# Four delta-rule chunks per PSUM bank, with whole-bank elementwise operations

### Which function is being tuned?

```python
decay = jnp.where(incl, jnp.exp(jnp.where(incl, diff, 0.0)), 0.0)
kb = k * beta[..., None]
vb = v * beta[..., None]
m = jnp.where(strict, jnp.einsum('bnhid,bnhjd->bnhij', kb, k) * decay, 0.0)
rhs = jnp.concatenate([vb, kb * jnp.exp(gc)[..., None]], axis=-1)
sol = lax.linalg.triangular_solve(m + eye, rhs, left_side=True, lower=True, unit_diagonal=True)
u, w = sol[..., :dv], sol[..., dv:]
attn = jnp.einsum('bnhid,bnhjd->bnhij', q, k) * decay
...
def step(s, xs):
    u_i, w_i, qg_i, attn_i, kd_i, gl_i = xs
    v_new = u_i - jnp.einsum('bhck,bhkv->bhcv', w_i, s)
    o_i = jnp.einsum('bhck,bhkv->bhcv', qg_i, s) + jnp.einsum('bhij,bhjv->bhiv', attn_i, v_new)
    s = s * gl_i[..., None, None] + jnp.einsum('bhck,bhcv->bhkv', kd_i, v_new)
    return s, o_i
...
o = rmsnorm(o, dn_norm_w) * jax.nn.silu(zf)
```

### What does the change do?

`psq4` hands out one whole bank for the four chunks of a step, and the next step takes the next of the four banks. The scratch tiles of the four chunks become neighbours, so operations that have no per-chunk scalar are done once for 512 columns in place of four times for 128: both Exps, the product with q k, the copies and additions of the squaring loop, the scaling by -1, Ln and Exp of the norm (four columns at once), and the last product. Matmuls, transposes, the state update and operations with a scalar per chunk stay as they were.

```diff
--- before.py
+++ after.py
@@ -876,7 +876,8 @@
                                      zs=zs[:, a:a + 128],
                                      dst=V(OAB[:, hd, lo + a:lo + a + 128], "OAB%d_%d" % (hd, t0))))
                     ci += 1
-                self.delta_group(l, hd, ctxs, S, side)
+                self.delta_group(l, hd, ctxs, S, side, zs_all=zs[:, 0:512],
+                                 dst_all=V(OAB[:, hd, lo:lo + 512], "OAB%d_%d" % (hd, t0)))
         self.scr_off = so
 
     def delta_chunk(self, l, p, hd, ci, C, smp, qn, kn, vs, zs, S, oab_dst):
@@ -1019,7 +1020,13 @@
         self.stt(oab_dst, po[:, 0:C], cp[:, cb + 168:cb + 169], zs, ALU.mult, ALU.mult)
         self.scr_off = so
 
-    def delta_group(self, l, hd, ctxs, S, side=()):
+    def psq4(self):
+        b = self.q4_i = (getattr(self, "q4_i", -1) + 1) % 4
+        key = "pss%d" % b
+        bank = V(self.t["pss"][b][:, :], key)
+        return bank, [V(self.t["pss"][b][:, q * 128:(q + 1) * 128], key) for q in range(4)]
+
+    def delta_group(self, l, hd, ctxs, S, side=(), zs_all=None, dst_all=None):
         t = self.t
         cp = t["cp"]
         cm = t["cm"]
@@ -1027,22 +1034,29 @@
         cb = l * CPL
         so = self.scr_off
         C = 128
+        nc4 = len(ctxs)
+        assert nc4 == 4
         mU = cm[:, CM_MU:CM_MU + C]
         pL = cm[:, CM_PL:CM_PL + C]
         idn = cm[:, CM_ID:CM_ID + C]
+        allb = {}
+        for nm in ("kbg", "kd", "vb", "gcb", "eT", "eL", "Nt", "Pt", "N2", "Nt2", "Pt2"):
+            a = self.scr(128 * nc4)
+            allb[nm] = a
+            for c, cx in enumerate(ctxs):
+                cx[nm] = V(a.ap[:, c * 128:(c + 1) * 128], (a.key[c],))
         for cx in ctxs:
             ci = cx["ci"]
             col = lambda q, ci=ci: V(COLS[:, ci, q * 4 + hd:q * 4 + hd + 1], "cols%d" % ci)
             cx["c"] = [col(q) for q in range(7)]
-            for nm in ("kbg", "kd", "vb", "gcb", "eT", "eL", "Nt", "Pt", "N2", "Nt2", "Pt2"):
-                cx[nm] = self.scr(128)
             cx["nwT"] = cx["Nt2"]
             cx["vn"] = cx["N2"]
             cx["osb"] = cx["Pt2"]
             cx["junk"] = cx["Nt"]
-        ssall = self.scr(8 * len(ctxs))
+        ssall = self.scr(8 * nc4)
         for ii, cx in enumerate(ctxs):
             cx["ss"] = ssall[:, ii * 8:(ii + 1) * 8]
+        ss4 = V(ssall.ap.rearrange("p (c e) -> p c e", e=8)[:, :, 0], ssall.key)
         side = list(side)
 
         def sidestep(k=1):
@@ -1050,75 +1064,76 @@
                 if side:
                     side.pop(0)()
         sidestep(4)
-        for cx in ctxs:
-            cx["pk"] = self.pssm(); self.tr(cx["pk"], cx["kn"], 128)
-        for cx in ctxs:
-            cx["pv"] = self.pssm(); self.tr(cx["pv"], cx["vs"], 128)
-        for cx in ctxs:
+        bk, qk_ = self.psq4()
+        for c, cx in enumerate(ctxs):
+            self.tr(qk_[c], cx["kn"], 128)
+        bv, qv_ = self.psq4()
+        for c, cx in enumerate(ctxs):
+            self.tr(qv_[c], cx["vs"], 128)
+        for c, cx in enumerate(ctxs):
             gc, beta, nbeta, egc, bge, edl, egl = cx["c"]
-            self.act(cx["kbg"], cx["pk"], AF.Copy, scale=bge)
-            self.act(cx["kd"], cx["pk"], AF.Copy, scale=edl)
-            self.ts("dve", cx["vb"], cx["pv"], beta, ALU.mult)
+            self.act(cx["kbg"], qk_[c], AF.Copy, scale=bge)
+            self.act(cx["kd"], qk_[c], AF.Copy, scale=edl)
+            self.ts("dve", cx["vb"], qv_[c], beta, ALU.mult)
             self.ts("dve", cx["gcb"], t["ones32"], gc, ALU.mult)
         sidestep()
-        for cx in ctxs:
-            cx["pg"] = self.pssm(); self.tr(cx["pg"], cx["gcb"], 128)
-        for cx in ctxs:
+        bg, qg_ = self.psq4()
+        for c, cx in enumerate(ctxs):
+            self.tr(qg_[c], cx["gcb"], 128)
+        for c, cx in enumerate(ctxs):
             gc = cx["c"][0]
-            self.stt(cx["eT"], cx["pg"], gc, mU, ALU.subtract, ALU.add)
-            self.stt(cx["eL"], cx["pg"], gc, pL, ALU.subtract, ALU.add)
-        for cx in ctxs:
-            self.act(cx["eT"], cx["eT"], AF.Exp)
-            self.act(cx["eL"], cx["eL"], AF.Exp, scale=-1.0)
+            self.stt(cx["eT"], qg_[c], gc, mU, ALU.subtract, ALU.add)
+            self.stt(cx["eL"], qg_[c], gc, pL, ALU.subtract, ALU.add)
+        self.act(allb["eT"], allb["eT"], AF.Exp)
+        self.act(allb["eL"], allb["eL"], AF.Exp, scale=-1.0)
         sidestep()
-        for cx in ctxs:
-            cx["pkk"] = self.pssm(); self.mm(cx["pkk"], cx["kn"], cx["kn"])
-        for cx in ctxs:
-            cx["pqk"] = self.pssm(); self.mm(cx["pqk"], cx["kn"], cx["qn"])
-        for cx in ctxs:
-            self.stt(cx["eL"], cx["pkk"], cx["c"][2], cx["eL"], ALU.mult, ALU.mult)
+        bkk, qkk = self.psq4()
+        for c, cx in enumerate(ctxs):
+            self.mm(qkk[c], cx["kn"], cx["kn"])
+        bqk, qqk = self.psq4()
+        for c, cx in enumerate(ctxs):
+            self.mm(qqk[c], cx["kn"], cx["qn"])
+        for c, cx in enumerate(ctxs):
+            self.stt(cx["eL"], qkk[c], cx["c"][2], cx["eL"], ALU.mult, ALU.mult)
             cx["N"] = cx["eL"]
-        for cx in ctxs:
-            self.tt("dve", cx["eT"], cx["pqk"], cx["eT"], ALU.mult)
             cx["attnT"] = cx["eT"]
+        self.tt("dve", allb["eT"], bqk, allb["eT"], ALU.mult)
         sidestep()
-        for cx in ctxs:
-            cx["pn"] = self.pssm(); self.tr(cx["pn"], cx["N"], 128)
-        for cx in ctxs:
-            self.cp("act", cx["Nt"], cx["pn"])
-            self.tt("dve", cx["Pt"], cx["pn"], idn, ALU.add)
+        bn, qn_ = self.psq4()
+        for c, cx in enumerate(ctxs):
+            self.tr(qn_[c], cx["N"], 128)
+        self.cp("act", allb["Nt"], bn)
+        for c, cx in enumerate(ctxs):
+            self.tt("dve", cx["Pt"], qn_[c], idn, ALU.add)
         L = 7
-        for cx in ctxs:
-            cx["cur"] = (cx["N"], cx["Nt"], cx["Pt"])
-            cx["alt"] = (cx["N2"], cx["Nt2"], cx["Pt2"])
+        cur = ("eL", "Nt", "Pt")
+        alt = ("N2", "Nt2", "Pt2")
         for k in range(1, L):
             sidestep()
-            for cx in ctxs:
-                Nc, Ntc, Ptc = cx["cur"]
-                cx["p1"] = self.pssm(); self.mm(cx["p1"], Ntc, Nc)
-            for cx in ctxs:
-                self.cp("act", cx["alt"][0], cx["p1"])
-            for cx in ctxs:
-                Nc, Ntc, Ptc = cx["cur"]
-                cx["p3"] = self.pssm(); self.mm(cx["p3"], cx["alt"][0], Ptc)
+            b1, q1 = self.psq4()
+            for c, cx in enumerate(ctxs):
+                self.mm(q1[c], cx[cur[1]], cx[cur[0]])
+            self.cp("act", allb[alt[0]], b1)
+            b3, q3 = self.psq4()
+            for c, cx in enumerate(ctxs):
+                self.mm(q3[c], cx[alt[0]], cx[cur[2]])
             if k < L - 1:
-                for cx in ctxs:
-                    cx["p2"] = self.pssm(); self.tr(cx["p2"], cx["alt"][0], 128)
-                for cx in ctxs:
-                    self.cp("dve", cx["alt"][1], cx["p2"])
-            for cx in ctxs:
-                Nc, Ntc, Ptc = cx["cur"]
-                self.tt("dve", cx["alt"][2], cx["p3"], Ptc, ALU.add)
-                cx["cur"], cx["alt"] = cx["alt"], cx["cur"]
-        for cx in ctxs:
-            cx["pw"] = self.pssm(); self.mm(cx["pw"], cx["kbg"], cx["cur"][2])
-        for cx in ctxs:
-            self.act(cx["nwT"], cx["pw"], AF.Copy, scale=-1.0)
+                b2, q2 = self.psq4()
+                for c, cx in enumerate(ctxs):
+                    self.tr(q2[c], cx[alt[0]], 128)
+                self.cp("dve", allb[alt[1]], b2)
+            self.tt("dve", allb[alt[2]], b3, allb[cur[2]], ALU.add)
+            cur, alt = alt, cur
+        assert cur == ("eL", "Nt", "Pt")
+        bw, qw = self.psq4()
+        for c, cx in enumerate(ctxs):
+            self.mm(qw[c], cx["kbg"], cx["Pt"])
+        self.act(allb["Nt2"], bw, AF.Copy, scale=-1.0)
         while side:
             side.pop(0)()
         for cx in ctxs:
             gc, beta, nbeta, egc, bge, edl, egl = cx["c"]
-            Pt = cx["cur"][2]
+            Pt = cx["Pt"]
             pvn = self.pssm()
             self.mm(pvn, Pt, cx["vb"], start=True, stop=False)
             self.mm(pvn, cx["nwT"], S, start=False, stop=True)
@@ -1133,20 +1148,16 @@
             self.mm(pds, cx["kd"], cx["vn"])
             self.stt(S, S, egl, pds, ALU.mult, ALU.add)
             self.tt("dve", cx["osb"], tq, pav, ALU.add)
-        while side:
-            side.pop(0)()
         for cx in ctxs:
             self.act(cx["junk"], cx["osb"], AF.Square, accum=cx["ss"][:, 0:1])
-        for cx in ctxs:
-            self.act(cx["ss"][:, 0:1], cx["ss"][:, 0:1], AF.Ln, bias=t["epsc"], scale=1.0 / 128)
-        for cx in ctxs:
-            self.act(cx["ss"][:, 0:1], cx["ss"][:, 0:1], AF.Exp, scale=-0.5)
+        self.act(ss4, ss4, AF.Ln, bias=t["epsc"], scale=1.0 / 128)
+        self.act(ss4, ss4, AF.Exp, scale=-0.5)
         for cx in ctxs:
```

(8 more changed lines are left out.)

### Where does the old version spend its time?

How to read it: one execution, slowest core, us unless ns; L and a number is a source line. 1 busy time by engine, 2 the same in 40 slices (tenths; PEclk the granted TensorE clock), 3 DMA queues, 4 the chain that set the end, 5 groups by cost and what they waited for, 6 DMA issues and landing times.

```text
span 11531.8 us, 146620 instructions; the slowest of 8 cores (11442.1 to 11531.8 us)
## 1 busy us (share of the span) xinstructions
PE 7527.5 (65%) x37720; PEld 4462.0 (39%) x37720; DVE 4939.9 (43%) x12689; ACT 5048.7 (44%) x12596; POOL 46.6 (0%) x91
## 2 busy tenths in 40 slices
PE   5656664788565666488756556657866655656887
PEld 4423542334342345233344234423334424532333
DVE  3433333465343333356534334335644433333554
ACT  4444444443444444444444444444444444444433
POOL 0000000000000000000000000000000000000000
PEclk6777776899677777689877777778977777777777
DMA  2002000311001110122100210121210020012111
GB/s 57 11 20 67 20 26 22 88 57 51 23 15 40 40 30 16 44 71 63 47 15 15 66 28 15 28 61 58 60 41 15 12 69 21 20 28 69 49 52 56
DMA packets 777193, 457.15 MB, mean 40 GB/s; under 512 B 30948, under 2 KB 757988, under 8 KB 776256
## 3 DMA queue, kind: packets, MB, share of 16 engines
q1 hardware_dynamic: 776392, 447.77, 14.0%
HBM read 417.72 MB, written 29.96 MB: 39 GB/s over the span
## 4 chain that ended last, share of the span: by engine, by line
PE 50%; ACT 17%; DVE 17%; issue 13%; DMA 2%; DVEq 1%; ACTq 1%; SPq 0%; POOL 0%; POOLq 0%
PE psb L280 32%; PE pss L280 14%; DVE SCR L320 7%; ACT SCR L306 6%; ACT L306 4%; PE pss L287 3%; ACT RB L306 2%; ACT H L306 2%; ACT wbf L469 2%; DVE SCR L313 1%; DMA stg<-w_in 1%; DVE H L325 1%; DVE H L320 1%; DVE RB L325 1%; PE psb L290 1%
## 5 line engine op out<-in xcount | busy, mean ns | idle before, releaser
L280 PE MATMUL psb<-H,wbf 128*128 128x512 bf16 (+1 forms) x14080 | 3016.1, 378 | 466.9 <-ACT wbf L469 225.8
L280 PEld LDWEIGHTS psb<-H,wbf 128*128 128x128 bf16 x14080 | 1301.3, 107 | 2153.7 <-issue 1240.4
L306 ACT ACTIVATE SCR<-psb 128x512 f32<-128x512 f32 (+5 forms) x1813 | 925.0, 518 | 1207.5 <-PE psb L280 783.9
L280 PE MATMUL psb<-RB,wbf 128*128 128x512 bf16 (+1 forms) x6400 | 1290.0, 361 | 170.1 <-ACT wbf L469 135.0
L280 PE MATMUL pss<-H 128*128 128x128 f32 (+2 forms) x4224 | 878.9, 339 | 778.3 <-ACT H L306 478.9
L320 DVE SCALAR_TENSOR_TENSOR SCR<-SCR,cp 128x512 f32<-128x512 f32 (+1 forms) x1920 | 1263.3, 658 | 201.8 <-DVE SCR L320 1.6
L306 ACT ACT_TABLE_LOAD x657 | 842.9, 1283 | 1132.1 <-PE psb L280 640.9
L469 ACT ACTIVATE wbf<-stg 128x1024 bf16<-128x1024 f32 (+1 forms) x812 | 755.1, 971 | 1111.1 <-PE psb L280 677.2
L280 PEld LDWEIGHTS pss<-H 128*128 128x128 f32 (+2 forms) x4224 | 680.0, 228 | 977.2 <-issue 962.9
L306 ACT ACTIVATE SCR<-SCR 128x512 f32<-128x512 f32 (+4 forms) x1221 | 620.8, 511 | 946.6 <-DVE SCR L320 874.0
L280 PEld LDWEIGHTS psb<-RB,wbf 128*128 128x128 bf16 x6400 | 566.7, 101 | 869.4 <-issue 404.3
(11 more groups left out here) (145 smaller groups left out, 7383.0 us busy)
## 6 DMA issues: line engine op xcount, KB each, us to landing
stg<-w_in SPq DMA_DIRECT2D x320, 512.0 KB, 4.9
stg<-ffn_w_in SPq DMA_DIRECT2D x192, 512.0 KB, 4.5
stg<-ffn_w_down SPq DMA_DIRECT2D x96, 512.0 KB, 3.4
stg<-wbr SPq DMA_DIRECT2D x128, 256.0 KB, 3.6
stg<-w_o SPq DMA_DIRECT2D x64, 512.0 KB, 5.3
H<-sd SPq DMA_DIRECT2D x224, 64.0 KB, 1.9
o_sd<-H SPq DMA_DIRECT2D x224, 64.0 KB, 1.6
stg<-xp SPq DMA_DIRECT2D x16, 512.0 KB, 4.8
```

What stands on the lines that cost most here:

```text
L280: self.P.op("pe", lambda e: e.matmul(out.ap, lhsT=lhsT.ap, rhs=rhs.ap, start=start, stop=stop), reads=self._rk(lhsT, rhs), writes=self._wk ...
L306: self.P.op("act", lambda e: e.activation(out=out.ap, in_=in_.ap, func=func, **kw), reads=self._rk(*rd), writes=wr)
```

### How fast was the old version?

| measure | value |
|---|---|
| time, median of two runs | 11574.08 us (11547.86 to 11600.31) |
| profiled execution | 11533.28 us |
| its span, slowest core | 11531.8 us |
| PE busy | 7527.5 us (65%), 37720 instructions |
| DVE busy | 4939.9 us (43%), 12689 instructions |
| ACT busy | 5048.7 us (44%), 12596 instructions |
| chain that ended last | PE 50%, ACT 17%, DVE 17%, issue 13% |
| of it on `pss` matmuls of L280 | 14% |
| granted TensorE clock, slowest core | 0.774 |

### What was predicted before the run?

No engine is full; the round trip between engines bounds the kernel. Per group, 4.0 plus 2.4 us lost against 1.9 and 1.4 saved gives 3.1; 32 groups make 100 us, the others break even: 11660 us, range 11480 to 11800.

### What happened to the run time?

The changed kernel takes 12561.39 us (median of 11 executions, 12443.8 to 12709.02) against 11574.08 us (10 executions), about 990 us more. Its profiled execution took 12342.35 us.

A forecast was written before the change was run, and what follows sets the result against it.

The forecast's parts named there:

- its own sum, 100 us: Whole kernel: 3.1 us more in each of 32 groups without a full next tile, together 100 us.
- PE's speed was taken as fixed: Squaring round without side work: 3.55 us before, about 0.8 us longer after, with no change of clock in the sum.
- The last round with the scaling after it: End of the squaring loop: loses its overlap three times, about 2.4 us more.
- 32 groups without a full next tile: Each such group goes from about 47 us to 50, by 3.1 us; together 100 us.
- The longer round trip: Squaring loop: copies wait for all four chunks, so a round gets about 0.8 us longer; five rounds give 4.0 us.
- The premise: Squaring round: a copy waits for all four chunks, then takes about 0.59 us on ScalarE or 0.69 us on DVE.
- The handover around ScalarE's copy: Squaring round: some 0.3 us, so the second product starts near 1.9 us after the first, 0.9 later than before.
- Groups with a full next tile: In these 32 groups convolution and its Silu set the rounds; loss and savings were to be about equal.
- the 0.3 us that was allowed: Rounds in groups with a full next tile: a loss of 0.3 us a round.
- The norm's Ln and Exp: Norm at the group's end: from 1.46 and 1.08 us to about 0.3 each, saving 1.9 us.
- The head of a group: Start of a group: separate banks free DVE from waiting behind ScalarE, saving an estimated 1.4 us.
- the 3.3 forecast: Head and norm of a group together: 3.3 us saved.

### Why was the prediction wrong?

The prediction was 11660 us, slower by 0.7%, with 11800 us as the upper end (its own sum, 100 us, gives 11674). The direction held; the size did not.

**The main cause.** In the squaring loop each chunk had a PSUM bank of its own, and ScalarE emptied one chunk's bank while PE worked on the next. With four chunks in one bank and one operation for all of them, PE stands still twice in each round, about 0.94 us each time, and TensorE's granted clock is at the lower level, 1.2 GHz, through most of these rounds (mean clock of an undisturbed die, median of its four cores, 0.781 before, 0.714 after). A round without side work grew from 3.55 to 6.84 us. With the loop alone put back, the kernel took 11395.5 us on an undisturbed die, against 12242 to 12295 for the full change and 11440 to 11462 before; with the loop alone changed, it took 1.086 times the time before. With PE's gaps filled by matmuls of no use, nothing else changed, the round took 4.59 us at full clock and the kernel 11694 to 11727 us. So of some 820 us that were lost on an undisturbed die, about 560 are the clock and about 260 are the longer round trips less what the change saves.

**The step that failed: PE's speed was taken as fixed.** The sum added 0.8 us to a round of 3.55 us that was read from a stretch at full clock, and kept that clock. The round grew by 3.29 us. In the stretch of the changed kernel that was looked at, the clock was 0.50 throughout. That added 2.25 us to each such round, more than twice the longer round trip itself. The same holds for what follows the rounds. The last round with the scaling after it was to cost 2.4 us more; from its first product to the first update of the state it took 5.07 us before (265.60 to 270.67) and 12.00 after (290.39 to 302.39), 6.93 more, and 8.24 with the gaps filled (277.95 to 286.19), 3.17 more. The serial state update of four chunks, whose code was not touched, took 9.58 us from its first to its last update in such a group (302.39 to 311.97) where it had taken 7.10 (270.67 to 277.77); it took over 9 us in 58 of the 64 groups of the changed kernel.

The Trainium skill, TensorE: Matmul & The Clock Gate, section "Loop structure matters more than you think", holds that the loop nest decides whether PE stays warm, and that copying results out of PSUM does no harm where the next matmuls follow at once. The runs agree with both halves: in the kernel before, PE's second product followed at once while ScalarE copied, and the clock was 1.00 in the four rounds looked at; in the changed one it had to wait for the copy, the clock was 0.50, and filling that wait gave some 560 us back.

**What this made of the groups.** The forecast was 3.1 us more for each of the 32 groups without a full next tile, 100 us in all, and nothing for the other 32. On core 0 of the two profiled kernels, from the last state update of one group to that of the next, the former went from 52.7 us on average to 68.3, some 500 us in all. The latter grew as well: 24 of them can be measured the same way, and went from 115.3 us (work between the groups included) to 126.3, some 260 us in all. With the gaps filled the two are 56.8 and 119.1 us.

**The longer round trip was undersized even at full clock.** With the gaps filled the kernel is still some 250 us slower than before, where 86 us were forecast. Forecast was 0.8 us more per round, measured at full clock 1.04 us (4.59 against 3.55). The premise, that a copy of the whole bank waits for the last chunk and then costs a full 512 columns, was right: ScalarE's took 0.60 us and the DVE's 0.69 us. The handover around ScalarE's copy was sized too small: the second product was to start 1.9 us after the first and started after 2.08 (264.18 to 266.26), with the copy beginning after 1.23 us and PE following 0.25 us after the copy's end.

**Groups with a full next tile were said to break even. They did not.** Rounds with a convolution went from 8.08 us (199.45 to 207.53) to 8.71 (208.83 to 217.54), from one Silu to the next, twice the 0.3 us that was allowed; their clock was 0.50 in both kernels. A later round of the same group, which has the l2 norm of the next tile beside it, went from 4.45 us (212.30 to 216.75) to 5.08 (222.75 to 227.83).

**The savings were only partly there.** The norm's Ln and Exp gave what was forecast: 2.74 us fell to 0.71, where 1.9 us of saving was expected. The head of a group, from its first transpose to the first squaring product, fell from 11.32 us (234.95 to 246.27) to 10.67 (248.16 to 258.83), a saving of 0.65 us and not 1.4. With the loop put back, a group without side work was 2.90 us shorter from norm to norm (45.28 against 48.18), near the 3.3 forecast; but the whole kernel gained only some 50 us, not 64 times 3.3 or 211 us. So most groups gave much less than this one. Which of their waits took the saving was not traced.

**What stays open.** It was not tried which of the two waits weighs more for the clock, or whether one without the other would have kept it. With four copies of 128 columns on a shared bank the waits were 0.54 and 0.68 us, and parts of the kernel still ran at the lower level (11731.75 us, mean clock 0.77).

### What carries over to other kernels?

Before four small operations are fused into one wide one, look at who overlaps with them: if PE works on the next chunk while another engine empties the last, the fused operation puts its whole width, 0.60 or 0.69 us here, on the round trip, whatever it saves in busy time. A price for PE's work read at full clock holds only as long as the clock stays there; where a change adds a wait to each turn of a loop, compute the sum at both clocks. Here fusing paid where nothing could overlap, as with the four-column Ln and Exp of the norm, 2.0 us less each time.

### What was not expected of the hardware?

Waits of about 0.94 us, none longer than 1.2 us, went before the fall of the clock in this loop: in one group the granted clock went from 0.81 to 0.50, and the eight matmuls of a step took 1.33 us, then 1.71, then 2.04 us. On another core the clock was already at 0.50 when the rounds began; it went up to 1.00 in the rounds of the kernel before and stayed at 0.50 through those of the changed one. Two useless 128x512 bf16 matmuls in each wait kept the clock at 1.00 in the four rounds looked at, and the kernel was some 560 us faster for such fillers in all gaps of the loop. In the kernel before the change, fillers of the same kind raised the mean clock of a die from 0.78 to 0.81 and gained at most 31 us: a higher mean clock by itself did not make that kernel faster to speak of.
